# Two convolution taps moved from half block 7 to half block 8 of the recurrence's turn

### Which function is being tuned?

```python
qkv_a = silu(causal_conv(qkv_a, conv_w))      # 4 taps, per channel
q_a, k_a, v_a = ...                            # 16 heads of 128
q_a = l2norm(q_a) * 128 ** -0.5; k_a = l2norm(k_a)
decay = exp(where(causal, g_cum[i] - g_cum[j], -inf))
u, w = solve(I + strict(k_beta k^T * decay), [v * beta, k_beta * exp(g_cum)])
# per chunk
v_new = u - w @ state
o = q_dec @ state + (q k^T * decay) @ v_new
state = state * chunk_decay + k_dec^T @ v_new
```

### What was edited?

One table entry moves: taps 2 and 3 of block 1 leave half block 7 and become the first convolution work of half block 8. Nothing else is touched; counts of instructions are the same on all engines, and the order on TensorE, ScalarE, GpSimd and SP is the same.

```diff
-        TAPS = {4: ((0, (0, 1)),), 5: ((0, (2,)),), 6: ((0, (3,)), (1, (0, 1))), 7: ((1, (2, 3)),), 8: ((2, (0, 1, 2, 3)), (3, (0,))), 9: ((3, (1, 2, 3)),),
+        TAPS = {4: ((0, (0, 1)),), 5: ((0, (2,)),), 6: ((0, (3,)), (1, (0, 1))), 8: ((1, (2, 3)), (2, (0, 1, 2, 3)), (3, (0,))), 9: ((3, (1, 2, 3)),),
```

### What does the profiler show before the change?

The page is one execution under the profiler, slowest core; times in us unless marked ns, Lnnn a source line. Parts: engine busy times, 40 slices in busy tenths (PEclk is TensorE's granted clock), DMA queues, the critical chain, the costliest instruction groups (busy, mean ns, idle before and its releaser), DMA issues.

```text
span 3952.5 us, 73085 instructions
## 1 busy us (share of the span) xinstructions
PE 3804.2 (96%) x28822; PEld 3610.3 (91%) x28822; DVE 2792.9 (71%) x3774; ACT 1888.4 (48%) x2849; POOL 204.3 (5%) x194
## 2 busy tenths in 40 slices
PE   2999999999999999999999999999999999999998
PEld 1999999999999999999999999999987898989888
DVE  7788887757777778888675675565576666666675
ACT  1546555335544355555533554454565433343355
POOL 0111211000000012121000000000000100000000
PEclk8999999999999999999999999999999999999999
DMA  9543433864468834344485434444534445555433
GB/s 396 177 143 139 142 137 139 309 214 141 146 235 306 283 148 144 137 144 143 141 317 197 144 141 164 180 169 176 187 120 152 171 171 193 184 187 182 181 139 128
DMA packets 137169, 716.41 MB, mean 181 GB/s; under 512 B 37184, under 2 KB 37632, under 8 KB 60800
## 3 DMA queue, kind: packets, MB, share of 16 engines
q1 hardware_dynamic: 111456, 631.31, 44.3%
q10 hardware_dynamic: 25504, 82.13, 5.8%
HBM read 711.22 MB, written 2.16 MB: 180 GB/s over the span
## 4 chain that ended last, share of the span: by engine, by line
PE 84%; DVE 7%; ACT 3%; issue 3%; DMA 2%; DVEq 0%; ACTq 0%; SPq 0%
PE bank L278 17%; PE bank L280 17%; PE bank L279 17%; PE bank L295 8%; PE bank L296 4%; PE bank L2347 2%; PE bank L317 2%; PE bank L2349 2%; PE bank L2348 2%; ACT Wh L343 2%; PE bank L321 2%; DMA raw<-in_ada 1%; PE bank L319 1%; DVE Wl L349 1%; PE bank L320 1%
## 5 line engine op out<-in xcount | busy, mean ns | idle before, releaser
L343 ACT CAST Wh<-raw 128x1024 fp32r<-128x1024 f32 x1124 | 1169.5, 1047 | 1677.1 <-PE bank L280 1235.7
L349 DVE TENSOR_TENSOR Wl<-raw,Wh 128x1024 fp32r<-128x1024 f32 x1124 | 1385.9, 1238 | 796.1 <-ACT Wh L343 792.2
L278 PE MATMUL bank<-H,Wh 128*128 128x256 f32 x5440 | 1599.6, 294 | 0.8 <-ACT WS L2180 0.8
L279 PE MATMUL bank<-H,Wh 128*128 128x256 f32 x5440 | 1540.8, 283 | 0.0
L280 PE MATMUL bank<-H,Wl 128*128 128x256 f32 x5440 | 1540.3, 283 | 0.0
L278 PEld LDWEIGHTS bank<-H,Wh 128*128 128x128 f32 x5440 | 1044.7, 192 | 27.8 <-issue 17.5
L279 PEld LDWEIGHTS bank<-H,Wh 128*128 128x128 f32 x5440 | 1045.1, 192 | 11.3 <-issue 8.6
L280 PEld LDWEIGHTS bank<-H,Wl 128*128 128x128 f32 x5440 | 1044.0, 192 | 0.0
L295 PE MATMUL bank<-H,Wh 128*128 128x512 f32 x1280 | 448.8, 396 | 4.3 <-DVE WS L336 4.2
L296 PE MATMUL bank<-H,Wl 128*128 128x256 f32 x1280 | 357.5, 279 | 0.0
L295 PEld LDWEIGHTS bank<-H,Wh 128*128 128x128 f32 x1280 | 240.7, 188 | 63.3 <-issue 5.2
(11 more groups left out here) (413 smaller groups left out, 4815.7 us busy)
## 6 DMA issues: line engine op xcount, KB each, us to landing
raw<-in_stream SPq DMA_DIRECT2D x560, 1024.0 KB, 4.8
WS<-in_ada ACTq DMA_DIRECT2D x94, 512.0 KB, 6.2
raw<-in_ada SPq DMA_DIRECT2D x32, 1024.0 KB, 7.5
gm_more<-in_ada ACTq DMA_DIRECT2D x20, 512.0 KB, 6.6
WS<-rows_d ACTq DMA_DIRECT2D x16, 512.0 KB, 5.0
KR<-in_ada ACTq DMA_DIRECT2D x14, 512.0 KB, 6.8
raw<-in_stream SPq DMA_DIRECT2D x8, 512.0 KB, 6.8
X<-in_x_t SPq DMA_DIRECT2D x1, 2048.0 KB, 17.0
```

The source lines that it names most:

```text
L278: pe.matmul(out[:, 0:T], wh, xh[:, kt, :], start=first, stop=False)
L279: pe.matmul(out[:, 0:T], wh, xl[:, kt, :], start=False, stop=False)
L343: act.copy(Wh[:, n % 4, :], raw[:, (sbk + 2) % 4, k * (D // 2):(k + 1) * (D // 2)]).then_inc(hi_ready, 1)
L349: dve.tensor_tensor(Wl[:, n % 4, :], raw[:, (sbk + 2) % 4, k * (D // 2):(k + 1) * (D // 2)], Wh[:, n % 4, :].bitcast(F32), ALU.subtract).t ...
```

### How fast was the old version?

| what | value |
|---|---|
| median of 3 runs | 3953.85 us (3952.75 to 3954.02) |
| profiled execution, its own time | 3954.35 us |
| span of the profiled execution | 3952.5 us |
| TensorE busy | 3804.2 us, 96% of the span |
| VectorE busy | 2792.9 us, 71% |
| ScalarE busy | 1888.4 us, 48% |
| GpSimd busy | 204.3 us, 5% |
| mean granted TensorE clock | 0.988 of full speed |

### What was predicted before the run?

TensorE was taken as the bound, waiting for VectorE's vn in each full turn. 14 turns x 1.03 us = 14.4 us, added to 3953.85, gave 3968.3 us (0.36% slower), range 3963.8 to 3971.6.

### Did it help?

About level: a run takes 0.36% more time than it did.

The changed kernel takes 3963.82 us (median of 9 runs, 3959.55 to 3966.74) against 3952.75 us (9 runs, 3942.33 to 3954.66) for the kernel before: ratio 1.0036, 95% interval 1.0028 to 1.0045. That is 11 to 18 us slower, 14.2 us at the middle; the two medians alone are 11.1 us apart. The forecast was 14.4 us or 0.36% slower. The profiled execution of the changed kernel took 3965.01 us, with a span of 3963.2 us.

What follows compares the result with a forecast made beforehand.

Steps and rivals of the forecast that it cites:

- TensorE is the bound, VectorE counts where TensorE waits for it: Whole run: TensorE busy 96%, VectorE 71%; a VectorE edit matters only by what it does to a wait of TensorE.
- Removal from half block 7 gives nothing, the idle time grows to 1.8 us: Half block 7, ahead of the copy of WT: VectorE's idle time grows from 0.74 to about 1.8 us, gain 0.
- 1.03 us for the pair behind S, and the stretch 6.57 us long: Half block 8: the moved taps cost 1.03 us; from S to vn takes 6.57 us instead of 5.54.
- `vn` has no slack, TensorE loses 0.12 us there already: At out_second: vn comes late, costing TensorE some 0.12 us a turn, so added work behind S delays TensorE fully.
- The turn 64.3 us long, in all 14 turns: Each full turn grows from 63.27 to 64.3 us, with a new TensorE wait for vn, about 1.0 us, 14 times.
- SiLU is not held up: ScalarE's tanh starts 0.75 us later, ends near 363.0, ahead of SiLU at 363.36; cost nothing.
- The shared port: Rival: GpSimd makes the pair dear in half block 7, so moving it is not slower; 0.7 us gained, 3953.2 us, chance 4%.
- The clock: Rival: a longer TensorE stall drops its clock, 2.9 us lost each, 41 us more in 14 turns, 4009 us, chance 1%.
- The third term of the rivals, the wait for `Zm64`: TensorE's wait each turn for Zm64 (line 1290), taken as 0.30 us in the sums of what rivals could win back.
- given back later: Rival: TensorE's two other waits in the turn shrink after the stall, 7.0 us back, 3961.3 us, chance 5%.

Runs made afterwards that it cites:

- left_out: Kernel before, with taps 2 and 3 of block 1 not computed in the 14 full turns (a one-element memset replaces each): ratio 1.0002, turn 63.27 us.
- one_tap: Against the kernel before, only tap 3 of block 1 moves to half block 8, tap 2 stays in half block 7: ratio 1.0012, turn 63.65 us.
- best: Kernel before with all four taps of block 1 in half block 7 and tap 0 of block 2 ahead of the copy of S: ratio 0.9978, turn 62.63 us.
- late_reset: Kernel before, with GpSimd's reset of half of Mm run later, behind its wait for out_second: ratio 0.9993, turn 63.27 us.
- quad: Against the kernel before, all four taps of block 1 stand behind S in half block 8: ratio 1.0064, turn 64.90 us.
- again: The changed kernel timed once more beside the kernel before on one chip: 3967.25 against 3950.43 us, ratio 1.0033.
- spread: As the changed kernel, but tap 3 of block 2 and tap 0 of block 3 stand in half block 9: ratio 1.0039 to the kernel before.
- two_two: Against the kernel before, taps 0 and 1 of block 1 move to half block 7, taps 2 and 3 behind S in half block 8: ratio 1.0010.
- all_in_7: Against the kernel before, taps 0 and 1 of block 1 move from half block 6 to 7, ahead of taps 2 and 3: ratio 0.9977, turn 62.75 us.

### Why was the prediction right?

- *TensorE is the bound, VectorE counts where TensorE waits for it.* Right: two taps in half block 7 could be taken out for nothing (left_out), one tap behind `S` could not.
- *Removal from half block 7 gives nothing, the idle time grows to 1.8 us.* Right: 1.82 us, and left_out shows it by itself.
- *1.03 us for the pair behind S, and the stretch 6.57 us long.* Right: 1.02 and 6.57. one_tap shows that the pitch is the price.
- *`vn` has no slack, TensorE loses 0.12 us there already.* Right: the stall grew by the full 1.03 us, and best, which gives `vn` 0.25 us of slack, wins the 0.11 us back.
- *The turn 64.3 us long, in all 14 turns.* Right. The new row of TensorE's wait came out smaller than said: 12.6 us in 14 (0.89 to 1.07 each), since its bracket leaves out what modelled ends cover. The time it cost is 14.4.
- *SiLU is not held up.* Right: `tanh` has an idle time of 0.61 us ahead of it, waiting for the last tap, ends at 362.71 + 1.06 = 363.77, and SiLU starts at 364.06. The prediction had 363.0 and 363.36 on the time scale of the old turn; the spare time was 0.3 us and not 0.4.
- *The shared port.* Dismissed for the right reason: late_reset gives 0.05 us to the pair and nothing to the turn. By the rule that the prediction cites from the Trainium skill (SBUF — State Buffer, Who interferes with whom) it would have been 0.24 us, an estimate; the trace does not agree.
- *The clock.* It stayed at 1.00 in the turns with this change, so the forecast is untouched. But the 1% for a fall rested on a row that was misread. The window of 2840.50 to 2845.00 in the earlier trace rows stands behind no wait: TensorE is busy for 4.50 of its 4.50 us, and ran without a gap ahead of it. The wait of 3.9 us ended at 2921.25, and behind it the clock was at the lower level:

```profile
2921.25 6.65 PE L2115 MATMUL bank<-WS,KR 128*128 128x256 f32 x16 [3.95 <-DVE WS L2203]
```

```profile
2921.25:2927.25 6.00, 6.00 (x14) 4.83 (x15) 5.27 (x8) 4.40 (x13) 0.00 (x0) 0.50 0.08 15
```

The price, 2.9 us a fall, was not right either. It came from a window that starts 7 us after the wait of 23.9 us had ended, and the clock was at its lower level in those 7 us as well. In quad a fall cost 1.24 and 1.43 us. What speaks for 1.00 in the changed turns is that waits of TensorE of 0.88 to 1.07 us, 56 in the traces of after, again, spread and two_two, were followed by no fall.
- *The third term of the rivals, the wait for `Zm64`.* Mis-sized: 0.30 us a turn read from its bracket, 0.51 measured (all_in_7). It moved nothing in the forecast, as that wait did not change, but "given back later" would have been priced at 14 x (0.51 + 0.20) = 9.9 us, not 7.0.

That the median, 3963.82 us, falls into the range at all is luck. The forecast was 3968.3, and the range began at 3963.8. The sum of the change was right, its base was not: 3953.85 us stood on three executions, and the other six of the kernel before, in the same comparison, took 3942.33 to 3954.66. The 1.5 us added on either side came from the scatter of those three, 1.3 us, where 29 executions of one kernel scatter over 19. The size of the step and its mechanism were foreseen; the absolute time was not, to some microseconds.

The span's shortfall of 3.7 us against the sum lies outside the recurrence's full turns, in stages that the change does not touch, and the trace of the kernel before is the long one there (see the run again). Its granted clock was 0.988 against 0.990 in the changed kernel's. Part of the shortfall is not so explained: between the two recurrences both traces have 20.5 us at the lower level, and 0.9 us are missing all the same.

### What carries over to other kernels?

Between two waits of a helper engine there is a stretch that sets when the bound engine goes on, and idle time on the wrong side of the wait does not help it: place work by the brackets on both sides, and not by half blocks or by what runs beside it. To find the stretch, look for a consumer that starts a constant 0.05 us after its producer in every turn, and compare the time across it with a turn where the producer is early; the bracket alone showed nothing at `vn` and half the cost at `Zm64`. And before a window of the clock is read as standing behind a wait, look for the wait's own row: its bracket, and the time at which it ended. A tap of 256 columns that has to wait for the one in front of it costs 0.625 us here where the same tap costs 0.40 without.

### What did the runs show of the hardware?

- Beside GpSimd's decays, taps that take 0.34 and 0.48 us record 1.36 and 1.18; beside its reset the pair records 1.16 against 1.11. What GpSimd does to a neighbour on VectorE can't be read from the fact that both run.
- A wait of TensorE of 2.0 to 2.4 us is followed by the lower clock in some places and not in others: in 2 of 14 turns of quad, and, in the kernel before, within 1 us of the end of four of the five waits of 2.2 to 2.4 us. The wait of 3.9 us has it in all twelve traces.
- Executions of one kernel differ in good part by the granted clock. Of the 29 executions of the kernel before beside the run again, the five with a mean clock of 0.991 took 3939.92 to 3949.72 us, and the fourteen with 0.988 or 0.989 took 3946.15 to 3959.36. In the traces the clock dips, among other places, between the two recurrences, where this change has no part. The stage from turn 8 of layer 0 to turn 1 of layer 1 took 836.10 us in the kernel before and 829.27 in one_tap, whose share of it is 0.4 us longer by its edit:

```profile
675.15:1511.25 836.10, 828.09 (x6699) 802.01 (x6698) 595.93 (x821) 375.56 (x601) 17.93 (x17) 0.99 0.61 218
```

```profile
676.17:1505.44 829.27, 822.41 (x6702) 796.63 (x6700) 596.23 (x822) 375.90 (x602) 17.98 (x17) 1.00 0.62 220
```

In the kernel before, a window within it ran at 0.62; in one_tap the windows around the same place are at 1.00:

```profile
1366.00:1375.00 9.00, 9.00 (x44) 8.28 (x45) 1.33 (x2) 0.00 (x0) 0.00 (x0) 0.62 0.83 176
```

```profile
1360.00:1425.00 65.00, 63.85 (x468) 58.41 (x467) 41.85 (x71) 33.45 (x52) 1.04 (x1) 1.00 0.41 122
```

Over the stage, the trace of the kernel before has 20.5 us at the lower level and that of one_tap 6.8. Half of the 13.7 us between them is 6.9 us, and the stages differ by 7.2. The other traces go the same way: taken without the full turn at its end, the stage of the six with under 7 us at the lower level takes 763.9 to 765.8 us, that of the two with 13.7 us 770.6 and 770.7, and that of the three with 20.5 us 772.0 to 772.8. No wait of TensorE over 0.7 us stands beside most of these dips, and their cause is not shown. A change of 7 us in such a stage is as large as what half of these edits bring, so a turn's length says more of an edit than a run's time.
